# Delta rule with values and outputs from one product, paired linear-attention heads, and a last layer of 258 columns

**Trace summary.** One profiled execution on the slowest core, in us unless ns is written; L12 is line 12 of the kernel. 1 busy time (PEld: TensorE's weight loads), 2 busy tenths in 40 slices (PEclk: granted clock), 3 DMA queues, 4 the chain that ended last, 5 costly groups with the idle time before them and its releaser, 6 DMA issues.

```text
span 1383.0 us, 27722 instructions
## 1 busy us (share of the span) xinstructions
PE 1331.8 (96%) x11328; PEld 1272.7 (92%) x11328; DVE 914.7 (66%) x1504; ACT 782.1 (57%) x1448; POOL 505.1 (37%) x525
## 2 busy tenths in 40 slices
PE   6899999999999899999989999999999999999997
PEld 6898888898999799999877989999999898999997
DVE  6886673855456787767684458667588435866664
ACT  2554663644564555645677567545478655754643
POOL 0699997983022041302125032203133303130303
PEclk9899999999999999999999999999999999999999
DMA  9766543432565356565423345555554244555551
GB/s 385 251 228 228 184 155 99 155 130 92 165 184 180 111 157 206 186 182 149 140 70 107 126 132 171 180 171 180 151 171 152 79 134 125 168 174 178 172 156 54
DMA packets 63501, 221.91 MB, mean 160 GB/s; under 512 B 7904, under 2 KB 10000, under 8 KB 62352
## 3 DMA queue, kind: packets, MB, share of 16 engines
q1 hardware_dynamic: 63376, 220.15, 50.4%
HBM read 219.06 MB, written 1.05 MB: 159 GB/s over the span
## 4 chain that ended last, share of the span: by engine, by line
PE 84%; POOL 7%; DVE 5%; DMA 1%; SPq 1%; ACT 1%; issue 1%; DVEq 0%; POOLq 0%; ACTq 0%
PE bank L1414 82%; POOL w_ada_late L2723 3%; PE bank L1417 2%; POOL arena L2725 2%; DVE weights_lo L2193 2%; DVE arena L2201 1%; SPq L1362 1%; POOL arena L2766 1%; DMA arena<-in_w_early 1%; DMA w_ada_late<-in_w_late 0%; DVE residual L2201 0%; POOL arena L2721 0%; ACT arena L1781 0%; DVE residual L2193 0%; DVE small L2635 0%
## 5 line engine op out<-in xcount | busy, mean ns | idle before, releaser
L2193 DVE TENSOR_TENSOR weights_lo<-raw_weights,weights_hi 128x1024 fp32r<-128x1024 f32 (+1 forms) x367 | 455.0, 1243 | 246.4 <-ACT weights_hi L1787 245.6
L1787 ACT CAST weights_hi<-raw_weights 128x1024 fp32r<-128x1024 f32 (+1 forms) x367 | 378.6, 1033 | 383.4 <-PE bank L1414 373.5
L1414 PE MATMUL bank<-hin_hi,weights_hi 128*128 128x256 f32 (+2 forms) x1576 | 469.1, 298 | 9.7 <-POOL hin_lo L2690 4.3
L1414 PE MATMUL bank<-hin_hi,weights_lo 128*128 128x256 f32 (+2 forms) x1576 | 452.3, 287 | 0.0
L1414 PE MATMUL bank<-hin_lo,weights_hi 128*128 128x256 f32 (+2 forms) x1576 | 451.3, 286 | 0.0
L1414 PE MATMUL bank<-u_hi,weights_hi 128*128 128x272 f32 (+2 forms) x1312 | 381.5, 291 | 9.4 <-POOL u_lo L2690 6.2
L1414 PE MATMUL bank<-u_hi,weights_lo 128*128 128x272 f32 (+2 forms) x1312 | 376.0, 287 | 0.0
L1414 PE MATMUL bank<-u_lo,weights_hi 128*128 128x272 f32 (+2 forms) x1312 | 375.2, 286 | 0.0
L1414 PEld LDWEIGHTS bank<-hin_hi,weights_hi 128*128 128x128 f32 x1576 | 301.1, 191 | 20.6 <-issue 11.4
L1414 PEld LDWEIGHTS bank<-hin_lo,weights_hi 128*128 128x128 f32 x1576 | 300.9, 191 | 1.6 <-issue 1.0
L1414 PEld LDWEIGHTS bank<-hin_hi,weights_lo 128*128 128x128 f32 x1576 | 301.0, 191 | 0.0
(11 more groups left out here) (145 smaller groups left out, 1075.1 us busy)
## 6 DMA issues: line engine op xcount, KB each, us to landing
raw_weights<-in_weights SPq DMA_DIRECT2D x343, 512.0 KB, 3.7
w_ada_late<-in_w_late SPq DMA_DIRECT2D x32, 512.0 KB, 3.9
raw_weights<-in_weights SPq DMA_DIRECT2D x24, 384.0 KB, 3.0
arena<-in_w_early SPq DMA_DIRECT2D x8, 1024.0 KB, 11.6
arena<-in_bias SPq DMA_DIRECT2D x8, 256.0 KB, 2.9
residual<-in_x SPq DMA_DIRECT2D x1, 1024.0 KB, 13.9
out_x<-residual SPq DMA_DIRECT2D x8, 128.0 KB, 2.0
constants<-in_consts SPq DMA_DIRECT2D x1, 952.0 KB, 15.6
```

The costliest lines, as they stand in the source:

```text
L1414: return e.matmul(dst, left, right, start=start, stop=stop)
L1787: e.copy(unit_hi(i), unit_raw(i)).then_inc(S["split_hi"], 1)
L2193: return e.tensor_tensor(dst, a, b, op)
```

**Starting point.**

| what | value |
|---|---|
| median of 3 runs | 1385.84 us |
| profiled execution, its own time | 1384.84 us |
| its span in the profile | 1383.0 us |
| granted TensorE clock, mean | 0.986 |
| TensorE matmuls busy | 1331.8 us (96%), 11328 records |
| VectorE / ScalarE / GpSimd busy | 914.7 (66%) / 782.1 (57%) / 505.1 us (37%) |
| TensorE busy in 0 to 40 us | 24.18 us |
| TensorE busy in 40 to 120 us | 75.74 us |
| TensorE busy in 120 to 240 us | 117.86 us |
| TensorE busy in 240 to 360 us | 120.00 us |
| TensorE busy in 1200 to 1370 us | 170.00 us |
| GpSimd busy in 120 to 240 us | 107.84 us |
| TensorE in the chain of waits | 84% of the span |

**Reference program.**

```python
    # gated delta rule, one chunk of 64 frames after the other
    def step(state, inp):
        q_n, k_n, u_n, w_n, qk_n, g_n = inp
        v_new = u_n - jnp.einsum("bhck,bhkv->bhcv", w_n, state)
        o_n = (jnp.einsum("bhck,bhkv->bhcv", q_n * jnp.exp(g_n)[..., None], state)
               + jnp.einsum("bhij,bhjv->bhiv", qk_n, v_new))
        g_last = g_n[..., -1]
        k_dec = k_n * jnp.exp(g_last[..., None] - g_n)[..., None]
        state = state * jnp.exp(g_last)[..., None, None] + jnp.einsum("bhck,bhcv->bhkv", k_dec, v_new)
        return state, o_n
...
    o = o * lax.rsqrt(jnp.mean(jnp.square(o), axis=-1, keepdims=True) + RMS_EPS)
    o = o * norm_w.astype(jnp.float32) * jax.nn.silu(z.astype(jnp.float32).reshape(b_, s_, A_HEADS, A_DV))
...
    # second block; N_META = 16 meta tokens stand ahead of the frames
    for i in range(DEPTH_2):
        ...
        h = h + jnp.concatenate([o_gla, o_fox], axis=-1) @ w_out[i]
        h = h + conv_ffn(rms_norm(h, ffn_norm[i]), w_up[i], conv_w[i], conv_b[i], w_down[i])
    return rms_norm(h, final_norm)[:, N_META:]
```

**Modification.** Delta rule: the query chunks (scaled by their decay) are copied beside the negated w in blocks of 128 columns, and one product of such a block with the state gives the value correction in 64 rows and the state's part of the outputs in the other 64 (`dg_v`; `dg_oq` is gone). The outputs thus stand with frames on partitions; their norm is a reduction along the free axis on VectorE, and four transposes a group (`dg_ot`) turn them back, in place of the product with ones (`dg_o_norm`). The gate by z moves from GpSimd into VectorE's gain. The second spread of the decay sums (`dg_gc`, four small products a group) is gone, and VectorE reads both halves from the first. `dg_kw` leaves out the chunks whose result isn't used (chunk 0). Linear attention's outputs are issued for two heads in alternation. In the early modulation, pieces 4 to 7 have two k tiles of four on TensorE in place of one. In the last layer w_out, up and value products take 258 columns in place of 272, and down products 256.

```diff
-    def weights(self, source, k0, k1, c0, c1, operand, T, evac, tag):
+    def weights(self, source, k0, k1, c0, c1, operand, T, evac, tag, first=0):
...
+                                   raw=v, first=first, columns=T + 2 * (v in LAYER_NORM)))
...
+def tokens_of(f):
+
+    return SEQ if f == 0 else LAST2 if f == LAYERS else LEN2
...
-            o.weights(down, 8 * g * P, (8 * g + GROUP_TILES[g]) * P, 0, D, u_operand(("uf", f, g)), T, evac_down(g), f"down{f}{g}")
-
+            o.weights(down, 8 * g * P, (8 * g + GROUP_TILES[g]) * P, 0, D, u_operand(("uf", f, g)), SEQ if f == LAYERS else T, evac_down(g),
+                      f"down{f}{g}", first=T - SEQ if f == LAYERS else 0)
+
+        lead = LEAD if f == LAYERS else 0
         for g in range(NG):
             k0, k1, g0 = 8 * g, 8 * g + GROUP_TILES[g], 0
             if g > 0:
                 g0 = 4
-                o.weights(up, 0, D, (gate_at + k0) * P, (gate_at + k0 + g0) * P, operand, T, evac_gate_tile(g, 0), f"up{f}{g}a")
+                o.weights(up, 0, D, (gate_at + k0) * P, (gate_at + k0 + g0) * P, operand, T, evac_gate_tile(g, 0), f"up{f}{g}a", first=lead)
...
-        o.weights(("w_out_2", l), 0, D, 0, D, u_operand(("o2", l)), LEN2, evac_out(l), f"w_out{l}")
-        ffn(l + 1, ("w_up_2", l), ("w_down_2", l), x_operand(("ffn", l)), LEN2, KF, 0)
+        o.weights(("w_out_2", l), 0, D, 0, D, u_operand(("o2", l)), tokens_of(l + 1), evac_out(l), f"w_out{l}", first=LEAD * (l + 1 == LAYERS))
+        ffn(l + 1, ("w_up_2", l), ("w_down_2", l), x_operand(("ffn", l)), tokens_of(l + 1), KF, 0)
...
-            yield from do("ada_early", e)
+            yield o.put("ada_early", e, lasts=2.35 if e < 4 else 1.6)
...
-        yield from do("ada_direct", j)
+        yield o.put("ada_direct", j, lasts=2.0 if j < 2 else 4.0)
...
+        put("dg_qq", g)
...
-        for h in range(GLA_HEADS):
-            yield from grab(("gla_o", l, h), 2)
-            yield from do("gla_o", l, h)
-            go(norm_out(l, h, ("gla_o", l, h)))
+        for i in range(GLA_HEADS // 2):
+            yield from grab(("gla_o", l, 2 * i), 2)
+            yield from grab(("gla_o", l, 2 * i + 1), 1)
+            yield from do("gla_o", l, i)
+            for h in (2 * i, 2 * i + 1):
+                go(norm_out(l, h, ("gla_o", l, h)))
...
+        def chunk_out(g, n):
+            b = bank("dg_oa" if n in (1, 2) else "dg_ob", g)
+            return b[:, 0:2 * P] if n % 2 else b[:, 2 * P:4 * P]
+
+
+        def w_and_queries(g, n, part_):
+            x = arena[:, DBUF + 3072 * (g % 2) + 1536:DBUF + 3072 * (g % 2) + 2304].rearrange("p (h n c) -> p h n c", h=2, n=3)
+            side = n % 2 if part_ == "w" else 1 - n % 2
+            return x[:, :, n - 1:n + 2:2, side * CH:(side + 1) * CH] if n == 1 else x[:, :, n - 1, side * CH:(side + 1) * CH]
+
+        def w_q_block(g, hh, n):
+            a = DBUF + 3072 * (g % 2) + 1536 + (3 * hh + n - 1) * P
+            return arena[:, a:a + P]
...
-                for k in (3, 7):
+                for n, k in enumerate((3, 7) if j < 2 else (2, 3, 6, 7)):
                     for m in range(4):
-                        t = mm(b[:, m:m + 1], w[:, k, m * P:(m + 1) * P], cact[:, k:k + 1], k == 3 and m == 0, False)
+                        t = mm(b[:, m:m + 1], w[:, k, m * P:(m + 1) * P], cact[:, k:k + 1], n == 0 and m == 0, False)
...
-                    h, l = xh[:, k, 0:T], xl[:, k, 0:T]
+                    h, l = (x[:, k, un["first"]:un["first"] + T] for x in (xh, xl))
...
             def dg_gb(g):
-                b, c = enter("dg_gb", g), enter("dg_gc", g)
-                rows = g_rows.rearrange("p (a r j) -> p r a j", a=2, r=2)
+                b = enter("dg_gb", g)
                 pe.wait_ge("rows_v", 6)
                 for hh in range(2):
-                    mm(b[:, hh * SEQ:(hh + 1) * SEQ], C("ident", 1, rows=8, at=2 * g + hh).broadcast_to([8, P]), g_rows)
-                for hh in range(2):
-                    for r in range(2):
-                        t = mm(c[half(r), hh * P:(hh + 1) * P], C("ident", 1, rows=8, at=2 * g + hh).broadcast_to([8, CH]), rows[:, r])
+                    t = mm(b[:, hh * SEQ:(hh + 1) * SEQ], C("ident", 1, rows=8, at=2 * g + hh).broadcast_to([8, P]), g_rows)
                 t.then_inc(S["dg_gb"], 1)
...
-                        t = mm(banks_of[r][:, i * CH:(i + 1) * CH], KW(g)[half(r), i, :], XT(g)[half(r), i, :])
+                        if (i % 2, r) != (0, 0):
+                            t = mm(banks_of[r][:, i * CH:(i + 1) * CH], KW(g)[half(r), i, :], XT(g)[half(r), i, :])
...
             def dg_v(g, n):
-                b = enter("dg_v", g, n)
+                if n != 2:
+                    enter("dg_oa" if n == 1 else "dg_ob", g)
+                b = chunk_out(g, n)
                 pe.wait_ge("dg_minus_w", 2 * at("dg_minus_w", g))
+                pe.wait_ge("dg_qe", 2 * at("dg_qq", g))
                 pe.wait_ge("dg_state", 2 * at("dg_state", g, n - 1))
                 for hh in range(2):
-                    t = mm(b[half(n), hh * P:(hh + 1) * P], MINUS_W(g)[:, 4 * hh + n, :], STATE(g)[:, hh, :])
+                    t = mm(b[:, hh * P:(hh + 1) * P], w_q_block(g, hh, n), STATE(g)[:, hh, :], n != 2 and hh == 0, True, True)
                 t.then_inc(S["dg_v"], 1)
-
-            def dg_oq(g, n):
-                b = enter("dg_o", g)
-                pe.wait_ge("dg_state", 2 * at("dg_state", g, n - 1))
-                pe.wait_ge("dg_qe", 2 * at("dg_qe", g) - 1)
-                for hh in range(2):
-                    mm(b[:, hh * SEQ + n * CH:hh * SEQ + (n + 1) * CH], STATE(g)[:, hh, :], qkv_chunk(g, 0, hh, n), n == 1 and hh == 0, False)
...
-            def dg_o(g, r):
-                b = enter("dg_o", g)
-                pe.wait_ge("dg_vn", at("dg_vn", g, r + 2))
+            def dg_o(g, a):
+                pe.wait_ge("dg_vn", at("dg_vn", g, a + 2))
                 pe.wait_ge("dg_qkt", at("dg_qkt", g))
                 for hh in range(2):
-                    for n in (r, r + 2):
+                    for n in ((1, 2), (0, 3))[a]:
                         i = 2 * hh + n // 2
-                        t = mm(b[:, hh * SEQ + n * CH:hh * SEQ + (n + 1) * CH], VNEW(g)[half(r), i, :], QKT(g)[half(r), i, :], False, (r, hh, n) == (1, 1, 3))
+                        t = mm(chunk_out(g, n)[half(n + 1), hh * P:(hh + 1) * P], QKT(g)[half(n), i, :], VNEW(g)[half(n), i, :], False, True, True)
                 t.then_inc(S["dg_o"], 1)
 
-            def dg_o_norm(g):
-                b = enter("dg_o_norm", g)
-                pe.wait_ge("dg_o_square", at("dg_o_square", g))
-                mm(b[:, :], C("ones"), O_SUM(g)).then_inc(S["dg_o_norm"], 1)
+            def dg_ot(g):
+                b = enter("dg_ot", g)
+                pe.wait_ge("dg_o_scaled", 4 * at("dg_o_scale", g))
+                turned(b, lambda i: O_UNIT(g)[:, i, :]).then_inc(S["dg_ot"], 1)
...
-            def gla_o(l, h):
-                i, o0 = h // 2, 64 * (h % 2)
-                b = enter("gla_o", l, h)
+
+            def gla_o(l, i):
+                b = [enter("gla_o", l, 2 * i + r) for r in range(2)]
                 pe.wait_ge("gla_state", 2 * at("gla_state", l, 4))
                 pe.wait_ge("scaled", scaled_rank(l, "gq", i))
                 for c in range(5):
                     a, n = (0, META) if c == 0 else (META + (c - 1) * CH, CH)
-                    t = mm(b[:, a:a + n], hist[o0:o0 + 64, 2 * c + i, :], gq[o0:o0 + 64, i, a:a + n])
+                    for r in range(2):
+                        t = mm(b[r][:, a:a + n], hist[half(r), 2 * c + i, :], gq[half(r), i, a:a + n])
...
                 for r, name in enumerate(("dg_kw", "dg_kw_odd")):
-                    dst = MINUS_W(g).rearrange("p (i r) n -> p r i n", r=2)[:, r]
-                    e.mul(dst, blocks(bank(name, g)[:, 0:4 * CH]), -1.0).then_inc(S["dg_minus_w"], 1)
+                    src = bank(name, g)[:, 0:4 * CH].rearrange("p (h a c) -> p h a c", h=2, a=2)
+                    e.mul(w_and_queries(g, 2 - r, "w"), src if r else src[:, :, 1], -1.0).then_inc(S["dg_minus_w"], 1)
...
             def dg_o_square(g):
-                act.wait_ge("dg_o", at("dg_o", g, 1))
-                fn(O_SUM(g), by_head(bank("dg_o", g)[:, :]), ACT.Square).then_inc(S["dg_o_square"], 1)
+                for a in range(2):
+                    act.wait_ge("dg_o", at("dg_o", g, a))
+                    for n in ((1, 2), (0, 3))[a]:
+                        rows, p = half(n + 1), n // 2
+                        fn(O_SQ(g)[rows, p:p + 3:2, :], by_tile(chunk_out(g, n))[rows], ACT.Square).then_inc(S["dg_o_square"], 1)
 
             def dg_o_rsqrt(g):
-                x = O_SUM(g)
-                act.wait_ge("dg_o_norm", at("dg_o_norm", g))
-                fn(x, by_head(bank("dg_o_norm", g)[:, :]), ACT.Ln, bias=EPS["rms"], scale=1.0 / A_DK).then_inc(S["dg_o_rsqrt"], 1)
+                x = O_STAT(g)
+                act.wait_ge("dg_o_sum", at("dg_o_sum", g))
```

(93 more changed lines are left out.)

51 lines of the change are left out of this document (25 added, 26 removed).

**After the run.** Run time went down by 1.4%.

The changed kernel takes 1365.78 us (median of four runs, 1363.84 to 1368.24) against 1385.18 us before: a ratio of 0.9861, 95% interval 0.9840 to 0.9882, or 19.3 us. The profiled execution took 1363.84 us with a span of 1362.0 us, 21.0 us less than before.

What follows compares the result with a forecast made beforehand. TensorE was taken to bound the kernel where the change acts. From 1385.8 us, 10.7 for the last layer and 12.5 for the delta rule with paired heads came off, giving 1362.6; predicted 1363 us, 1355 to 1373.

Steps and rivals of the forecast that it cites:

- Columns: Last layer: 1248 matmuls lose 14 columns and 528 lose 16, together 25,900 columns or 11.4 us, taken as 10.7 us.
- Small float32 products: Delta rule: products, records and second spread gone or reoriented, 16 transposes added; three quarters of the busy time counted.
- Pairs of heads: Linear attention: pairing the heads may give 2 us of busy time, counted within the total taken at three quarters.
- Start: Early modulation: sixteen more one-column matmuls on TensorE against four VectorE operations fewer; nothing counted, 2 us either way.
- The way to slower: Delta rule: VectorE's new chain holds banks, delays branch a; TensorE idles some 27 us more, giving 1390 us; slower 0.02.

**Why the prediction was right in its total and wrong in its parts.**

The kernel was forecast at 1363 us, 1355 to 1373, and took 1365.78 us. It became faster because TensorE, busy for 96% of the span and unbroken on the chain of waits near the end, has less to do: its busy time fell by 20.8 us and the span by 21.0 us. The main cause is the delta rule's shorter list of float32 products (one joint product for values and outputs, a norm without a product, one spread of the decay sums), which made the kernel 15.5 us faster when it was the only change; narrowing the last layer alone gave 8.6 us. But three terms of the sum missed, two on one side and one on the other, and the misses cancelled: that the total came so near is in part luck.

| part | forecast | alone on the kernel before: ratio (interval) | us |
|---|---|---|---|
| last layer's columns | -10.7 | 0.9938 (0.9915 to 0.9961) | -8.6 |
| delta rule | -11.1 | 0.9888 (0.9871 to 0.9905) | -15.5 |
| linear attention by pairs | -1.5 | 0.9973 (0.9961 to 0.9985) | -3.7 |
| early modulation | 0, up to 2 either way | 1.0052 (1.0033 to 1.0072) | +7.2 |
| sum / whole change | -23.3 | 0.9861 (0.9840 to 0.9882) | -20.6 / -19.3 |

(Microseconds are the ratio's distance from 1 times the median before. The forecast took the busy times of the delta rule, 14.8 us, and of the pairs, 2 us, times three quarters; that is 12.6 us, rounded to 12.5 in its sum, which is therefore 23.2 us.)

- *Columns: held.* The forecast gave 10.7 us, from two windows of 10 us. Windows of 160 us give 125.1 and 119.8 ns a matmul, 5.3 ns times the 1776 narrowed matmuls, 9.4 us; with nothing else changed it measured 8.6 us (5.4 to 11.8). TensorE is busy for the whole of these windows in both kernels, at a granted clock of 1.00, so what a matmul gets shorter by, the layer gets shorter by.
- *Small float32 products: the discount was too large.* The forecast added up 14.8 us of busy time for the delta rule and took three quarters of it, 11.1 us, since small products overlap neighbours and waits come back between stages. Alone, this part measured 15.5 us (13.2 to 17.9). Of the two reasons, the overlap is there: the forms of this part fell by 15.0 us in the trace of that kernel, but TensorE's whole busy time by 11.9 us (1331.8 to 1319.9), four fifths. The waits did not come back: idle time fell from 51.2 to 49.3 us, and the span from 1383.0 to 1369.2 us, 13.8 us, at the same mean granted clock of 0.986. The profiled execution of the kernel before was 2.0 us below its median, which covers what is left to 15.5 us. That rows and time agree within 0.5 us is thus partly luck.
- *Pairs of heads: undersized.* The forecast guessed 2 us for issuing the linear attention's outputs for two heads in alternation, and three quarters of that, 1.5 us, in its sum. From 440 us on, the 80 records took 11.7 us before and 6.0 us in pairs, and with this change alone the kernel became 3.7 us faster (2.1 to 5.4). The Trainium skill, TensorEngine Tiling (Array Packing), Key Properties, says that different tiles of the array can run weight loads and matmuls in parallel; the trace agrees, at a factor of 1.95 for two tiles of 64 rows, though the two heads also write to two banks and no run separates the two.
- *Start: this step failed.* The forecast counted nothing for sixteen more small products on TensorE against four VectorE operations fewer. Alone they made the kernel 7.2 us slower (4.6 to 10.0). Such a product has one moving column, yet its records are not short: in the whole change 32 records took 3.63 us at the full clock and 6.46 us in the next block, where the granted clock was 0.54, near the lower of its two levels (1.2 and 2.4 GHz). In the kernel before that block had 16 records and took 2.56 us at 0.72. The fall of the clock comes with 16 records as well: in the other kernels with 16 in this block it took 1.93 to 3.55 us, depending on where the clock fell. They stand on the path to the modulation of input tiles 4 to 7, which came at 42.4 in place of 37.2 us, with VectorE idle for 5.27 us meanwhile. The Trainium skill, TensorE: Matmul & The Clock Gate, section LDWEIGHTS, says that a load takes its number of columns divided by 1.2, in ns, whatever the rows, which is 107 ns for 128; the trace agrees with 113 ns a record at the full clock, but not at the lower one, where a record took 202 to 222 ns. There the measurement decides. With the early part taken out of the changed kernel it took 1362.81 us, a ratio of 0.9822 (0.9791 to 0.9852) against 0.9861 (0.9840 to 0.9882) with it: probably faster without, though the intervals overlap. Of the 5.2 us by which the input tiles are then earlier, 2.1 us are left at the first mixing result and 0.7 us in the span of the two profiled executions (1361.3 and 1362.0 us), so what this part costs within the whole change is not settled.
- *The way to slower*, VectorE's longer chain in the delta rule starving the weight units of TensorE, didn't come: VectorE's busy time rose by only 10.7 us to 68%, and TensorE was busy for 80.00 of the 80 us from 200 to 280 us, as before.

Some of the early part's 7.2 us goes with a lower granted clock in most of the runs of the kernel with that part alone (0.974 to 0.982 in eight of ten, against 0.978 to 0.985 in those of before); at nearly equal clocks (0.986 and 0.985) the gap is 3 to 4 us. What lowers the clock there is open.

**What to carry to other kernels.**

Where one engine is busy for 96% of the span and filler work covers its waits, the busy time that small forms lose in the profile, rather than their mean durations times their number, gave the size of the gain, but not better than within some microseconds: 15.0 us by rows against 15.5 us measured for the delta rule, where the engine's own busy time fell by 11.9 us, and 5.7 against 3.7 us for the pairs of heads. Split a bundled change into its parts before judging it: here a total that fell within 3 us of the forecast held a part that, made alone, cost 7 us. A float32 product with one moving column cost about 227 ns of TensorE here even at the full clock (two records of 113 ns), so giving such products to TensorE to spare another engine, ahead of everything that waits for the result, lost.

**What the runs showed of the hardware.**

- Float32 products of one column leave two records each, of 113 ns at the full clock (3.63 us for 32) and 202 to 222 ns near the lower level (6.46 and 6.80 us for 32, 3.55 us for 16).
- Around such products at the start, TensorE's granted clock fell from 1.00 to 0.50 in the traces of all eight kernels, between 32 and 35 us. With only the early part changed, it was 1.00 up to 33 us and 0.50 from 34 us on, with TensorE busy throughout. The same block of 16 records behind the same 24 took 1.93, 2.56 or 3.55 us in different kernels. What decides the moment isn't shown.
- Two heads issued in alternation on the two halves of the array's rows halve the busy time (11.7 to 6.0 us for 80 records), while the mean duration of a record stays at 275 ns. In these rows only the busy column shows this gain.
- Of one kernel, that with the early part alone, four runs with a mean clock of 0.980 or 0.981 took 1391.8 to 1395.2 us and two at 0.986 1389.7 and 1390.3 us, so a part worth 3 us does not show in a few runs.
